# A two-layer hybrid encoder trunk on one core: stores no longer awaited at the meetings, x loaded first, two of the scan's last products on VectorE, the root table loaded ahead

## What was changed

Six edits.

- The store of the memory rows counts on a semaphore of its own (`memory_stored`), is not awaited in the opening, and is awaited by VectorE in layer 0's projection, before the first use of `q1` and `q2` after the tables. A gap of 18 x 1024 numbers is laid in front of `memT`, so that nothing is written over it meanwhile.
- SP loads x first. ScalarE squares x and takes its root before it turns to mem; VectorE makes x's inverse root before mem's.
- In the scan's last step the third and fourth product move from GpSimd to VectorE, on the semaphore `last_done`; the first skip moves ahead of the rotation, the second to the middle of its first half, and the rest of the rotation behind it.
- The four score stores have one semaphore each, which is not awaited in `peer_scores`; each load of the scores waits for its own, and ScalarE for all four before it writes over the buffer. Buffers are laid out anew for that.
- In layer 0's last passage the warm-up root stands ahead of all squares and reads `ident`; the first square of the second half waits for its own tile alone.
- The last block is gone: in layer 1 SP stores x tile by tile (tile 0 whole, the others in halves) as VectorE is done with them, and awaits the stores at the end of the section. `peer_experts` ends in `experts_end`, which clears 89 semaphores in place of 72.

```diff
+    def experts_end(self):
+
+        self.nc.all_engine_barrier(sems_to_clear=self.sems_and_scores)
...
                 e.wait_ge(cb_loaded, 32)
+                if k.layer == 0:
+                    e.wait_ge(k.memory_stored, 16)
...
                     for n, part in enumerate((0, 1, 2, 2)):
-                        e.wait_ge(g_done, 4 * j + n + 1)
+                        if j == 7 and n >= 2:
+                            e.wait_ge(last_done, n - 1)
+                        else:
+                            e.wait_ge(g_done, 4 * j + n + 1)
...
+                e.wait_ge(y_done, 6)
+                e.wait_ge(w_done, 16)
+                for n, (part, other) in ((2, (0, 1)), (3, (1, 0))):
+                    e.tensor_tensor(pr[:, 1, n, :], gr[:, 1, part, :], s5.E[:, other, 7, :], ALU.mult).then_inc(last_done, 1)
                 e.wait_ge(o_loaded, 32)
...
+                skip(0)
+                e.tensor_tensor(pre.t1, x1, cc, ALU.mult).then_inc(done, tl.one())
+                e.tensor_tensor(pre.t2, x2, ss, ALU.mult).then_inc(done, tl.one())
+                skip(1)
...
                     for n, (a, b) in enumerate(((g_re, er), (g_im, ei), (g_re, ei), (g_im, er))):
+                        if j == 7 and n >= 2:
+                            continue
...
                 for t in range(TT):
                     e.wait_ge(scalar_freed, 16 + 4 * (t + 1))
-                    e.dma_start(scores[t], s_all[:, t, :, :]).then_inc(s_stored, 16)
-                e.wait_ge(s_stored, 16 * TT)
+                    e.dma_start(scores[t], s_all[:, t, :, :]).then_inc(k.scores_stored[t], 16)
...
                     sem, _ = scores_landed(t)
+                    e.wait_ge(k.scores_stored[t], 16)
                     e.dma_start(scores_at(t), scores[t]).then_inc(sem, 16)
...
+                else:
+                    e.wait_ge(gated, NKEY + 1)
+                    e.dma_start(out_rows[:, 0, :], k.x_sb[:, 0, :]).then_inc(out_stored, 16)
+                    for n, (t, half) in enumerate(last_tiles):
+                        e.wait_ge(gated, NKEY + n + 2)
+                        some = slice(half * 512, (half + 1) * 512)
+                        e.dma_start(out_rows[:, t, some], k.x_sb[:, t, some]).then_inc(out_stored, 16)
+                    e.wait_ge(out_stored, 16 * (len(last_tiles) + 1))
...
+                    e.activation(k.ms[:, 0:TT], k.ident[:, 0:TT], ACT.Sqrt).then_inc(x_warmed, 1)
                     for half in range(2):
-                        squares_of_half(e, k, half, junk, [(gated, NKEY + 1 + (TT - 1) * half + t) for t in range(TT)], x_squared)
-                        if half == 0:
-                            e.wait_ge(x_squared, TT)
-                            e.activation(k.ms[:, 0:TT], k.ss[:, 0:TT], ACT.Sqrt).then_inc(x_warmed, 1)
+                        squares_of_half(e, k, half, junk, [(gated, NKEY + 1 + (TT - 1) * half * (t > 0) + t) for t in range(TT)], x_squared)
...
+                    e.dma_start(k.x_sb[:, :, :], i["x"][0].rearrange("(t p) d -> p t d", p=P)).then_inc(x_loaded, 16)
                     e.dma_start(pos[:, :], i["positions"]).then_inc(loaded, 16)
...
-                    e.dma_start(k.x_sb[:, :, :], i["x"][0].rearrange("(t p) d -> p t d", p=P)).then_inc(x_loaded, 16)
                     e.dma_start(k.mix_gain, k.at("g_mix")).then_inc(k.mix_gain_loaded, 16)
                     e.wait_ge(copied, 4)
-                    e.dma_start(scratch["memory"], memT[:, :, :]).then_inc(stored, 16)
+                    e.dma_start(scratch["memory"], memT[:, :, :]).then_inc(k.memory_stored, 16)
                     e.wait_ge(x_loaded, 16)
-                    e.wait_ge(stored, 16)
...
-                stored = k.sems[0]
-                e.dma_start(out[0].rearrange("(t p) d -> p t d", p=P), k.x_sb[:, :, :]).then_inc(stored, 16)
-                e.wait_ge(stored, 16)
```

More of the change, by code:

```diff
@@ L743, in _, with skip @@
                 cc, ss = bcast(k.cos[:, :, :], 2, 8), bcast(k.sin[:, :, :], 2, 8)
+                e.wait_ge(y_done, 6)
+                e.wait_ge(w_done, 16)
+                for n, (part, other) in ((2, (0, 1)), (3, (1, 0))):
+                    e.tensor_tensor(pr[:, 1, n, :], gr[:, 1, part, :], s5.E[:, other, 7, :], ALU.mult).then_inc(last_done, 1)
                 e.wait_ge(o_loaded, 32)
-                for q in range(2):
-                    u, v, dst, op = ((cc, ss, o_[:, :, :, 0, :], ALU.subtract), (ss, cc, o_[:, :, :, 1, :], ALU.add))[q]
-                    if q:
-                        e.wait_ge(done, tl.n)
-                    e.tensor_tensor(pre.t1, x1, u, ALU.mult).then_inc(done, tl.one())
-                    e.tensor_tensor(pre.t2, x2, v, ALU.mult).then_inc(done, tl.one())
-                    if q == 0:
-                        e.wait_ge(done, tl.n)
-                        e.tensor_tensor(dst, pre.t1, pre.t2, op).then_inc(done, tl.one())
+                def skip(q):
                     e.wait_ge(y_done, 4 * q + 4)
@@ L756, in _ @@
                                            in1=k.bank[6 + q][:, :], op0=ALU.mult, op1=ALU.add).then_inc(d_ready, 1)
-                    if q:
-                        e.wait_ge(done, tl.n)
-                        e.tensor_tensor(dst, pre.t1, pre.t2, op).then_inc(done, tl.one())
+                skip(0)
+                e.tensor_tensor(pre.t1, x1, cc, ALU.mult).then_inc(done, tl.one())
+                e.tensor_tensor(pre.t2, x2, ss, ALU.mult).then_inc(done, tl.one())
+                skip(1)
+                e.wait_ge(done, tl.n)
+                e.tensor_tensor(o_[:, :, :, 0, :], pre.t1, pre.t2, ALU.subtract).then_inc(done, tl.one())
+                e.wait_ge(done, tl.n)
+                e.tensor_tensor(pre.t1, x1, ss, ALU.mult).then_inc(done, tl.one())
+                e.tensor_tensor(pre.t2, x2, cc, ALU.mult).then_inc(done, tl.one())
+                e.wait_ge(done, tl.n)
+                e.tensor_tensor(o_[:, :, :, 1, :], pre.t1, pre.t2, ALU.add).then_inc(done, tl.one())
                 for t in range(TT):
@@ L1540, in peer_scores @@
     with ExitStack() as c:
+        qT = k.sb("p_qT", [P, HH, SEQ], ctx=c)
         s_all = k.sb("p_s", [P, TT, 2 * PH, NKEY], ctx=c)
@@ L1616, in peer_scores, with peer_experts @@
         k.scores_end()
-def peer_experts(k, hh_, hl_, scores, gates, acts, ring):
+def peer_experts(k, hh_, hl_, scores, gates, acts, ring, out_rows):
     nc = k.nc
@@ L1866, in evict @@
                     half = SET * q // HALF
+                    if q == 0 and t == 1:
+                        for some in range(TT):
+                            e.wait_ge(k.scores_stored[some], 16)
                     if q % (JOBS // 2) == 0 and t > 1:
@@ L2252, in _ @@
                     chunk(TURNS - 1, n, False, n == BODY - 1)
-        k.section_ends()
+        k.experts_end()
 def trunk(nc, i, out, scratch, debug=None):
@@ L2275, in trunk @@
         k.mix_gain_loaded = outer.enter_context(nc.semaphore("mix_gain_loaded"))
+        k.memory_stored = outer.enter_context(nc.semaphore("memory_stored"))
         k.sems = [outer.enter_context(nc.semaphore(f"s{n}")) for n in range(72)]
@@ L2280, in trunk @@
         k.cross_mem_loaded = outer.enter_context(nc.semaphore("cross_mem_loaded"))
+        k.scores_stored = [outer.enter_context(nc.semaphore(f"scores_stored{n}")) for n in range(TT)]
+        k.sems_and_scores = range(k.sems[0].num, k.scores_stored[-1].num + 1)
         k.all_sems = range(k.sems[0].num, k.sems[-1].num + 1)
@@ L2301, in trunk @@
             mem, memn, junk = (sb(n, [P, MT, DM], F32, c) for n in ("mem", "memn", "mem_junk"))
+            sb("mem_gap", [P, 18 * DM], F32, c)
             memT = sb("memT", [P, KT, MEM], F32, c)
             ss, ms, rs = (sb("mem_" + n, [P, MT], F32, c) for n in ("ss", "ms", "rs"))
-            loaded, vec, angles, sines, x_loaded, mem_loaded, squares_ready, to_root, rooted, rows_ready, pe_jobs, copied, stored = k.sems[0:13]
+            loaded, vec, angles, sines, x_loaded, mem_loaded, squares_ready, to_root, rooted, rows_ready, pe_jobs, copied = k.sems[0:12]
             x_squared, x_to_root, x_rooted = k.sems[13:16]
@@ L2350, in _ @@
                 def _(e):
+                    for half in range(2):
+                        squares_of_half(e, k, half, front[:, 0:512], [(x_loaded, 16)] * TT, x_squared)
+                    root_of_squares(e, k, x_to_root, x_rooted)
                     e.wait_ge(mem_loaded, 16)
@@ L2362, in _ @@
                          .then_inc(copied, 1)
-                    for half in range(2):
-                        squares_of_half(e, k, half, front[:, 0:512], [(x_loaded, 16)] * TT, x_squared)
-                    root_of_squares(e, k, x_to_root, x_rooted)
             k.section_ends()
@@ L2410, in trunk @@
                 cross_context.close()
-                peer_experts(k, hh_, hl_, scratch["scores"], scratch["gates"], scratch["acts"], ring)
-        with nc.Block() as block:
-            @block.sync
-            def _(e):
-                stored = k.sems[0]
```

(4 more changed lines are left out.)

11 lines of the change are left out of this document (5 added, 6 removed).

## What the kernel has to compute

```python
for l in range(DEPTH):                      # DEPTH = 2
    z = rms_norm(x, g_mix[l]) @ w_in[l]
    z_ret, z_swa, z_mla, z_s5 = jnp.split(z, SPLITS, axis=-1)
    y = concat[retention(z_ret), sliding window(z_swa), MLA(z_mla), s5_mixer(z_s5)]
    x = x + group_rms(y) @ w_out[l]
    x = x + memory_cross_attention(rms_norm(x, g_xa[l]), rms_norm(mem, g_mem[l]), ...)
    x = x + peer_ffn(rms_norm(x, g_ffn[l]), peer_wq[l], peer_keys[l], peer_u[l], peer_v[l])
return x

# s5_mixer: a linear scan over time with complex states h, then
y = (einsum(c_re, h_re) - einsum(c_im, h_im))
y = gelu(y + d_skip * u)
ag = y @ w_glu
return ag[..., :W] * sigmoid(ag[..., W:])

# peer_ffn: scores of every head against two sets of 128 keys, top 16 of the sums,
# a = gelu(u_tab[i] . h);  out = sum(gate * a * v_tab[i])
```

## Where the time went without the edit

| | us |
|---|---|
| median of 3 runs (3610.01 to 3614.53) | 3611.97 |
| the profiled execution | 3616.26 |
| its span | 3614.5 |
| TensorE busy in the span | 3471.2 (96%) |
| VectorE, ScalarE, GpSimd busy | 2597.9, 1417.3, 1644.1 |
| opening section | 0 to 26 |
| layer 0: projection, scan, mixers, cross, scores, experts | from 26, 130, 201, 296, 549, 661 |
| layer 1 | from 1818 |

### Profiler output for the unedited kernel

One profiled execution on the slowest core, in us unless ns is written; L12 is line 12 of the kernel. 1 busy time (PEld: TensorE's weight loads), 2 busy tenths in 40 slices (PEclk: granted clock), 3 DMA queues, 4 the chain that ended last, 5 costly groups with the idle time before them and its releaser, 6 DMA issues. The chain is left out here.

```text
span 3614.5 us, 51390 instructions
## 1 busy us (share of the span) xinstructions
PE 3471.2 (96%) x17778; PEld 3023.9 (84%) x17778; DVE 2597.9 (72%) x5066; ACT 1417.3 (39%) x2421; POOL 1644.1 (45%) x1144
## 2 busy tenths in 40 slices
PE   7989999999999999999988999999999999999999
PEld 6557877999999988888874777789999999888887
DVE  7865341599999678888788554406999995788886
ACT  4255343434344333333332544434344443433332
POOL 3731523476767632222156325244767775322221
PEclk9999999999999999999999899999999999999999
DMA  4113313598989899999730133136889989999996
GB/s 151 30 47 95 102 56 105 199 314 292 354 313 330 306 381 369 353 352 353 265 106 22 47 103 107 53 94 231 299 310 338 330 313 323 394 373 350 357 351 229
DMA packets 337900, 858.30 MB, mean 237 GB/s; under 512 B 36896, under 2 KB 157088, under 8 KB 334240
## 3 DMA queue, kind: packets, MB, share of 16 engines
q1 hardware_dynamic: 227104, 536.89, 44.0%
q0 software_dynamic: 73728, 268.47, 19.2%
q10 hardware_dynamic: 36864, 50.35, 3.8%
HBM read 743.37 MB, written 112.20 MB: 237 GB/s over the span
## 5 line engine op out<-in xcount | busy, mean ns | idle before, releaser
L1954 POOL DMA_INDIRECT t_stages<-in_peer_v,t_idx x256 | 256.3, 1001 | 726.9 <-DVE pair L2165 711.8
L1941 POOL TENSOR_TENSOR t_ul<-front,t_uh 128x1024 fp32r<-128x1024 f32 x168 | 402.6, 2397 | 206.3 <-ACT t_uh L1848 205.9
L2203 PE MATMUL pair<-h_high,t_uh 128*128 128x384 f32 x1376 | 472.6, 343 | 11.9 <-PEq L128 11.9
L2238 PE MATMUL pair<-h_high,t_ah 128*128 128x512 f32 x1536 | 474.7, 390 | 4.6 <-DVE h_high L2154 4.6
L2238 PE MATMUL pair<-t_v_early,t_ah 128*128 128x512 f32 x1536 | 473.0, 389 | 0.0
L2203 PE MATMUL pair<-h_low,t_uh 128*128 128x384 f32 x1376 | 461.5, 335 | 0.0
L2203 PE MATMUL pair<-h_high,t_ul 128*128 128x384 f32 x1376 | 461.4, 335 | 0.0
L343 POOL TENSOR_TENSOR x_w_low<-x_front,x_w_high 128x512 fp32r<-128x512 f32 x128 | 176.4, 1386 | 423.9 <-ACT x_w_high L336 234.8
L2238 PEld LDWEIGHTS pair<-h_high,t_ah 128*128 128x128 f32 x1536 | 289.1, 188 | 65.6 <-issue 5.7
L2238 PEld LDWEIGHTS pair<-t_v_early,t_ah 128*128 128x128 f32 x1536 | 288.1, 188 | 60.3 <-issue 0.8
L1858 ACT ACTIVATE t_act<-pair 128x384 f32<-128x384 f32 x256 | 126.0, 492 | 539.9 <-PE pair L2203 539.8
(11 more groups left out here) (437 smaller groups left out, 8114.7 us busy)
## 6 DMA issues: line engine op xcount, KB each, us to landing
front<-in_peer_u SPq DMA_DIRECT2D x256, 512.0 KB, 4.5
t_stages<-in_peer_v SPq DMA_DIRECT2D x256, 512.0 KB, 5.6
acts<-t_act ACTq DMA_DIRECT2D x256, 192.0 KB, 5.7
gates<-t_stages SPq DMA_DIRECT2D x96, 512.0 KB, 7.5
t_stages<-acts SPq DMA_DIRECT2D x256, 192.0 KB, 5.7
t_stages<-gates SPq DMA_DIRECT2D x32, 768.0 KB, 8.1
front<-gates SPq DMA_DIRECT2D x32, 768.0 KB, 7.8
p_w_raw<-in_peer_wq SPq DMA_DIRECT2D x64, 256.0 KB, 3.1
```

Source lines behind the costliest of these rows:

```text
L1941: e.tensor_tensor(ul[n % U_SLOTS], u[:, n % U_SLOTS, :, :], uh[n % U_SLOTS].bitcast(F32), ALU.subtract).then_inc(u_split, 1)
L1954: e.indirect_dma_start(value_slot[j % V_SLOTS], None, v_rows, bass.IndirectOffsetOnAxis(ap=idx[:, j:j + 1], axis=0)).then_inc(value_got[j ...
L2203: mm = e.matmul(out, a[n % U_SLOTS][:, q, :], b[:, 1:TT, q, :], start=(q == 0 and m == 0), stop=(q == KT - 1 and m == 2))
L2238: mm = e.matmul(k.bank[2 * t + half][:, :], l[:, s, (t - 1) * P:t * P], r[s][:, half * 512:(half + 1) * 512], start=(begins and m == 0), s ...
```

## Forecast, written ahead of the run

TensorE's matrix work in the expert part was taken as the bound, so only seams could gain: +0.2 - 6.8 - 5.6 - 1.2 - 4.4 = -17.8 us, from the median 3612.0 to 3594.2 us, range 3586 to 3603.

## Timing with the edit

Faster: a run takes 0.64% less time than it did.

| | before | after |
|---|---|---|
| median of 4 runs each, us | 3612.55 (3610.01 to 3614.53) | 3590.0 (3586.35 to 3597.62) |
| ratio, 95% interval | | 0.9936 (0.9921 to 0.995) |
| the same pair in a later comparison | 3614.34 (23 runs) | 3596.31 (6 runs), ratio 0.9946 (0.9929 to 0.9962) |
| the profiled execution: all, span | 3616.26, 3614.5 | 3586.35, 3584.6 |

The change is 18 to 23 us faster by the medians, 20 to 23 by the ratios. The profiled execution of after is its fastest run, so the two spans differ by 29.9 us, more than the medians do.

A forecast was written before the change was run, and what follows sets the result against it.

The forecast's parts named there:

- opening: Opening section: x loaded first, mem branch last, memory store not awaited; +0.2 us (slower), between -0.3 and +0.5, up to +3.
- scan's end, two layers: End of the S5 scan: products split over two engines and rotation moved later, output matmuls start sooner; -6.8 us, 0 to -12.6.
- scores, two layers: Meeting after the scores: without SP's wait for the last store ScalarE is last; -5.6 us, from -6.4 to -0.3.
- passage: Layer 0 to layer 1: table load and warm-up root moved ahead of the squares; -1.3 us, -1.2 after extra semaphores.
- end: End of the kernel: x stored in pieces, only 256 KB left after the last sum; -4.5 us, -4.4 after extra semaphores.
- step on the start of the output matmuls: End of the scan: the last matmuls can start 3.6 us sooner, 3.4 with a wait or two more.
- rival (2): Scan's end: clock does not fall, 16 output matmuls run at 0.39 us each; 2.5 us less per layer, 3589.2; chance 0.14.
- Rival (3): Behind the scores: stores stand ahead of the first loads, so the wait only moves; 5.3 us more, 3599.5; chance 0.09.
- Rivals (1): Scan's end: last products run at half clock and end where they did before; the 6.8 is gone, 3601.0; chance 0.13.
- (4): Half-clock scan products, stores ahead of the loads and late output pieces together: 3607.7, no measurable change; chance 0.06.
- (5): Expert part: TensorE at half clock as the third block's weights come late; slower, 3620 with 26 us of it; chance 0.03.
- a sign that the prediction had named as a sign of being wrong: Expert part: the prediction is wrong if this part itself gets longer or shorter; no size given.

The follow-up runs named there:

- the filled pause alone: The changed kernel with two idle 256-column matmuls in TensorE's pause ahead of the retention part's 56 matmuls: 3584.35 us, ratio 0.9921 against the kernel before.
- the joint version: The changed kernel with the retention pause filled, all four last scan products on GpSimd, rotation behind both skips, and the old opening: 3589.88 us, ratio 0.9928.

## Looking back

### Why the prediction was right, step by step

The forecast was 17.8 us less and 3594.2 us; the medians are 22.6 and 18.0 us less, and 3590.0 and 3596.3. The seams, each from its own rows:

| term | forecast | measured | from |
|---|---|---|---|
| opening | +0.2 | +0.4 | mean of six against seven profiles |
| scan's end, two layers | -6.8 | -11.0 | 70.4 to 64.9 each |
| scores, two layers | -5.6 | -5.4 | twice 2.78, less 0.1 each for the third block |
| passage | -1.2 | -1.2 | 9.87 to 8.63 |
| end | -4.4 | -4.65 | 8.04 to 3.39 |
| sum | -17.8 | -21.9 | |

**The opening** went as worked out: x landed at 8.9 (8.4 to 9.0 forecast), the x branch became the covered one, and the section's work ended with SP's issue at 24.97, between the 24.6 and 25.2 forecast.

**The scan's end** is the one mis-sized term. Its step on the start of the output matmuls held: 3.72 us sooner against 3.4. Its step on their length, left at the 9.19 us of the earlier trace rows, failed. The prediction knew from the earlier trace rows that 16 such matmuls in 9.19 us had to run partly at half clock, and put the full clock into rival (2), 2.5 us a layer, with a chance of 0.14. (Its 0.39 us for one matmul is 3.92 / 10 with one counted that stands only partly in the stretch; 7.13 / 16 is 0.45, so the full clock could give 2.06 us against the 9.19, not 2.9.) In the event it was the usual case: 7.13 us in seven of the eight scans of the changed order, worth 1.8 us a layer against the mean of the ten old ones, 8.9. These ten vary from 7.13 to 10.21 us, so the 9.19 of one profile was never a fixed length to be carried over. The reason given, that the rotation beside GpSimd makes both slow, was right, and the experiments sharpen it: the gain is the order's, and the split adds nothing to it. The Trainium skill (Trainium Architecture — The Big Picture, section What this means for kernel authors) says that VectorE and GpSimd share a port under an exclusive lock and do not divide its bandwidth. The rows come near that and fall a little short of it: four products at 4.93 and three rotations at 1.21 each would be 8.6 one after the other, and side by side they took 7.87; two products on either engine, 2.47 and 1.2 (an estimate from the same rows), took 3.5 together. Not all of VectorE's work slows GpSimd: the four products of the step before took 4.94 beside VectorE's rows on the PSUM banks, of which the first is this, in the kernel before:

```profile
173.31 0.66 DVE L715 TENSOR_TENSOR s_a<-pair,s_E 128x512 f32<-128x512 f32 x1
```

So on these products the second engine adds little, which fits that moving two of them was worth nothing.

**The scores** went as worked out. Rival (3), stores ahead of the first loads, fell: the third block's low part came 0.1 us later behind its meeting, not 2.8. Of the 3.1 us forecast in layer 0, 2.78 came in the first profile and 2.94 with the edit alone; what the rest is stays open.

**The passage and the end** held to 0.3 us. The row of 1.40 us was the right price of the table load with its root, not the 2.66 of the Trainium skill (ScalarE: Activation LUTs, section What ACT_TABLE_LOAD costs) that the prediction gives beside it: alone, the edit saved 1.35. My estimate of 0.1 us for 17 more semaphores, for which the prediction shows no row, is met; the clearing at the two kinds of meeting, in the kernel after and in the kernel before (ns):

```profile
L128 POOLq EVENT_SEMAPHORE_RANGE_CLEAR  x2: 521/521/521, 1803.3 to 3583.9; - x2
```

```profile
L120 POOLq EVENT_SEMAPHORE_RANGE_CLEAR  x9: 415/415/421, 25.5 to 3606.9; - x9
```

**Rivals (1), (4) and (5)** fell: in the last step's products the clock was full (1.00 in all eight scans of the changed order), pieces did not land late, and the expert parts lost the clock behind their meetings, at the start of their second phase and at their ends, where the kernel before loses it too. Once, in the kernel with all four products on GpSimd, layer 1's third block ran at half clock for 3.4 us, so what rival (5) feared can happen, but not at its size.

**The expert part** gave a sign that the prediction had named as a sign of being wrong: in the first pair it got shorter in layer 0, by 4.0 us besides the passage. TensorE's wait for VectorE before the second phase was 4.21 us before and 2.53 after, and behind it the kernel before ran at half clock for 6.8 us and the kernel after did not. Before, then after:

```profile
1315.71 1.19 PE L2238 MATMUL pair<-h_high,t_ah 128*128 128x512 f32 x2 [4.21 <-DVE h_high L2154]
```

```profile
1313.48:1320.31 6.83, 4.60 (x11) 0.50 0.71 224
```

```profile
1304.75 0.70 PE L2265 MATMUL pair<-h_high,t_ah 128*128 128x512 f32 x2 [2.53 <-DVE h_high L2181]
```

```profile
1302.23:1311.00 8.77, 6.25 (x28) 1.00 0.89 301
```

That is no effect of the change: from the meeting to the first of VectorE's sums layer 0's expert part took 1145.0 us in the mean of the seven profiles with the score edit and 1145.3 in that of the six without. Why the wait varies stays open.

**The spread** is what the prediction lacked. It took 2.5 us for it; the mixers of layer 0 alone swing by 6.5, and two profiles of one kernel lie 10 us apart. The first spans differ by 29.9 us, 8 more than the sum of the rows: 4.0 of it are that expert part, 2.0 the projection of layer 1 and 1.4 the two scans, which in the kernel before were longer than in the mean. The two medians of the changed kernel lie 6.3 us apart, one on either side of the forecast. That the second gain, 18.0, falls on the forecast's 17.8 is therefore luck in part: the rows add up to 21.9, and the scan's term was 4 us too small.

The single edits' ratios come to -9.8, -5.8, -2.9, +1.8 and +0.4 us, 16.3 in all, each uncertain by about 4 (the differences of the medians, -10.5, -7.3, -4.0, +0.9 and 0.0, come to 20.8); that is no contradiction to 18 to 23, and no proof of the small terms, which rest on rows.

### What to carry to other kernels

Of a row that lies on the path, read the granted clock of its own stretch before taking its duration for its price: a pause that an edit closes gives back the pause and part of the row behind it. Where two engines slow each other, first try to set one's work behind the other's, before dividing it between them. And where a kernel's runs differ by more than a term, take the term from the seam's rows in several profiles; the whole time of one edit of 1 to 4 us shows nothing.

### What the runs showed of the hardware

In the eleven profiles without a filled pause, TensorE stood for 0.78 to 1.00 us ahead of the 56 matmuls of 64 columns in 18 of the 22 retention parts. In 17 of these 18 the granted clock fell to half and the matmuls took 9.9 to 12.2 us, though TensorE was busy throughout. In the 18th (0.88 us, layer 0 of the first profile of after) and in the four where the pause was 0.64 us or less, the clock stayed full and they took 6.4 to 6.5 us. Filled with two matmuls that nobody reads, it stayed full in all four retention parts (the filled pause alone and the joint version). That gave back 6.7 us in layer 0 (101.61 to 94.92, against the second profile of after; against the first, which had kept its clock, 0.2) and 2.9 in layer 1 (98.73 to 95.82), where the 56 matmuls gained 4.6 but a stretch at half clock, 6.8 us long, came later in the section.

The same program met this in some executions and not in others (6.47 and 12.21 us for the same 56 matmuls). The Trainium skill (TensorE: Matmul & The Clock Gate, section What's actually happening) says that the monitor behind the clock runs free of the kernel's start, so that one kernel's ramp varies from run to run. That is said of the start of a kernel; the two profiles show such a difference in the middle of one, and no run here shows what it comes from.
